# VectorE drains the two shared banks at the head of a group's last V step

## The diff under test

The call of `sum_up(g)` in VectorE's program goes from behind the step's rows to the head of the step.

```diff
             for t in range(AHEAD * GROUP, len(TILES)):
                 kind, g, j = TILES[t]
+                if (kind, j) == ("V", GROUP - 1):
+                    sum_up(g)
                 if t + SPLIT_AHEAD < len(TILES):
                     v_split_lo(t + SPLIT_AHEAD)
...
                 rows(rows_in_segment(t // GROUP, j, GROUP))
-                if (kind, j) == ("V", GROUP - 1):
-                    sum_up(g)
```

## The computation

```python
expert = e1 * PEER_NKEYS + e2              # 8 heads x 16 picks = 128 experts per token
u   = jnp.take(u_tab, it, axis=0)
act = jax.nn.gelu(jnp.einsum('pd,pkd->pk', xt, u)) * gt
vv  = jnp.take(v_tab, it, axis=0)
out = jnp.einsum('pk,pkd->pd', act, vv)
```

## Baseline

| | us |
|---|---|
| median of 3 runs (lowest, highest) | 3846.07 (3841.76, 3855.5) |
| the profiled execution, its own time | 3849.52 |
| span of that execution, first to last instruction | 3847.7 |
| TensorE busy | 3469.6 (90%) |
| VectorE busy | 2644.8 (69%) |
| ScalarE busy | 838.4 (22%) |
| GpSimd busy | 842.1 (22%) |

### Its profile

How to read it: one execution, slowest core, us unless ns; L and a number is a source line. 1 busy time by engine, 2 the same in 40 slices (tenths; PEclk the granted TensorE clock), 3 DMA queues, 4 the chain that set the end, 5 groups by cost and what they waited for, 6 DMA issues and landing times.

```text
span 3847.7 us, 52712 instructions
## 1 busy us (share of the span) xinstructions
PE 3469.6 (90%) x22838; PEld 2940.3 (76%) x22838; DVE 2644.8 (69%) x3298; ACT 838.4 (22%) x1004; POOL 842.1 (22%) x516
## 2 busy tenths in 40 slices
PE   8999998993899976798997889999999999999898
PEld 6889977882788865546886778777778877887787
DVE  3874643799687379945998766666676666776645
ACT  2542223001121001101002422112222221212233
POOL 0000000223311023321221023333343333333300
PEclk9999999996999988899999999999999999999999
DMA  3432234788678777886887488889998988999854
GB/s 126 148 137 80 91 121 185 286 338 311 260 293 296 278 283 281 296 360 257 312 323 299 175 305 351 353 349 363 366 365 334 344 351 349 371 360 354 321 192 175
DMA packets 177255, 1071.69 MB, mean 279 GB/s; under 512 B 16256, under 2 KB 49152, under 8 KB 49408
## 3 DMA queue, kind: packets, MB, share of 16 engines
q0 software_dynamic: 73728, 536.90, 36.2%
q1 hardware_dynamic: 100992, 514.64, 35.8%
q10 hardware_dynamic: 2304, 16.78, 1.1%
HBM read 1047.29 MB, written 20.97 MB: 278 GB/s over the span
## 4 chain that ended last, share of the span: by engine, by line
PE 58%; DVE 23%; DMA 12%; issue 5%; ACT 2%; POOL 0%; DVEq 0%; SPq 0%; POOLq 0%; ACTq 0%
PE bank L882 22%; PE bank L638 12%; DVE gath L1264 7%; DMA gath<-in_peer_v,pick_i 5%; PE bank L660 4%; DMA ring<-in_peer_v 3%; DVE acc L1270 2%; PE bank L634 2%; PE bank L832 2%; PE bank L908 2%; PE bank L910 2%; PE bank L909 2%; PE bank L635 2%; PE bank L636 2%; DMA gath<-in_peer_u,pick_i 1%
## 5 line engine op out<-in xcount | busy, mean ns | idle before, releaser
L638 PE MATMUL bank<-hT,ring 128*128 128x256 f32 (+1 forms) x3680 | 810.9, 380 | 17.6 <-DVE hT L1359 16.2
L638 PEld LDWEIGHTS bank<-hT,ring 128*128 128x128 f32 x3680 | 695.1, 190 | 122.6 <-DVE hT L1359 16.9
L1770 POOL DMA_INDIRECT gath<-in_peer_v,pick_i x256 | 504.5, 1971 | 1056.9 <-DVE acc L1270 1006.0
L1770 POOL DMA_INDIRECT gath<-in_peer_u,pick_i x256 | 337.4, 1318 | 1727.3 <-DVE dots L1264 982.1
L1270 DVE SCALAR_TENSOR_TENSOR acc<-gath,gates,acc 128x2048 f32<-128x2048 f32 x256 | 601.3, 2349 | 86.1 <-DMA gath<-in_peer_v,pick_i 78.3
L882 PE MATMUL bank<-hT,ring 128*128 128x256 f32 x2656 | 598.5, 387 | 43.7 <-DVE S L1725 43.7
L1264 DVE CUSTOM_DVE_ANT_0 gath<-gath,h 128x2048 f32<-128x2048 f32 x256 | 582.8, 2290 | 56.5 <-DMA gath<-in_peer_u,pick_i 50.6
L882 PEld LDWEIGHTS bank<-hT,ring 128*128 128x128 f32 x2656 | 513.0, 194 | 123.4 <-DVE S L1725 47.1
L908 PE MATMUL bank<-S_r,yT_r 128*128 128x512 f32 x1024 | 404.2, 395 | 19.8 <-issue 8.4
L910 PE MATMUL bank<-S_r 128*128 128x512 f32 x1024 | 400.2, 391 | 0.0
L882 PE MATMUL bank<-hT,h 128*128 128x256 f32 x1440 | 328.6, 389 | 38.0 <-DVE S L1725 38.0
(11 more groups left out here) (278 smaller groups left out, 4517.0 us busy)
## 6 DMA issues: line engine op xcount, KB each, us to landing
ring<-in_w_in SPq DMA_DIRECT2D x96, 1024.0 KB, 4.8
ring<-in_peer_uT SPq DMA_DIRECT2D x83, 1024.0 KB, 9.5
ring<-in_peer_v SPq DMA_DIRECT2D x77, 1024.0 KB, 7.8
ring<-in_wq SPq DMA_DIRECT2D x64, 1024.0 KB, 6.3
h<-in_peer_v SPq DMA_DIRECT2D x51, 1024.0 KB, 7.8
h<-in_peer_uT SPq DMA_DIRECT2D x45, 1024.0 KB, 11.4
ring<-in_w_out SPq DMA_DIRECT2D x32, 1024.0 KB, 5.0
gate_scr<-yT ACTq DMA_DIRECT2D x16, 1024.0 KB, 3.9
```

The source lines that it names most:

```text
L638: mm = pe.matmul(banks[i % 4][:, 0:n], ring[:, slot, k * P:(k + 1) * P], rhs(k), start=(k == 0), stop=(k == KT - 1))
L1770: pool.indirect_dma_start(gath[:, slot, :], None, A[("peer_u", "peer_v")[table]], bass.IndirectOffsetOnAxis(ap=pick_i[:, b, k:k + 1], axis ...
```

## Expected

TensorE was bound by waits for the drain, which stood in VectorE's program behind rows waiting for DMA. Waits 67.7 plus clock 25.5 take 93.2 us off 3849.5, giving 3756.3; less 3.5 for the median, 3753 us, range 3732 to 3795.

## Timing with the edit

Change in run time: -2.4%.

The changed kernel takes 3752.73 us (median of 4 runs, 3750.52 to 3759.19) against 3846.09 before: a ratio of 0.9758, 95% interval 0.974 to 0.9775. The profiled execution took 3750.52 us against 3849.52, 99.0 us less, with a span of 3748.7.

What follows compares the result with a forecast made beforehand.

Steps and rivals of the forecast that it cites:

- The drain stands behind rows that wait for gathers: VectorE at V segment ends: the drain is late behind rows waiting for DMA; TensorE waits 13 times, 81.7 us.
- Waits left, 14 us in all: TensorE's drain waits at V1, V3, V4, V7, V8, V11 and V12 stay, 0.7 to 3.05 us each; six others go.
- The clock, 25.5 us: U segments after drain waits: 35.0 us lost to the lower clock, less five remaining waits at 1.9 us each.
- The sum: 67.7 us of waits plus 25.5 of clock, 93.2 us: profiled execution 3756.3, median 3.5 lower, 3753 us.
- Rows and gathers catch up in the U segment: VectorE's idle time ahead of the gelu's first half, 13.8 us, shrinks to 5 to 9 and still absorbs passed rows.
- DMA: U and V pairs shorten from 108.7 to 101.5 us, needing 380 instead of 355 GB/s, which DMA can give.
- V13 and V14 for nothing: Drains there go ahead of a low part of a V tile; counted as nothing, at worst 2 x 2 us.
- The first rival: DMA gives part back: rows at V ends come 2.5 us later, gain 53 us, 3793 us; chance 0.18.
- The second: No change: DMA keeps up only 355 GB/s over a pair, time stays at 3846 us; chance 0.05.
- The third: Slower: TensorE stops for low parts of V tiles late in V segments, 33 us lost, 3879 us; chance 0.03.
- The fourth: Everything goes: rows stay on time, no drain wait left, 117 us gained, 3730 us; chance 0.04.

Runs made afterwards that it cites:

- the two partial kernels: Drain first only at V2, V5 and V12, or only at the ten other ends, otherwise the kernel before: 3815.99 us and 3787.9 us.
- rows dealt anew: Kernel before, drain behind the rows, the same 256 rows dealt one a step in V and 1.46 in U segments: 3766.54 us, ratio 0.9796.
- one row more: Changed kernel with the drain ahead of the last row of the step before the last V tile's: 3739.4 us, ratio 0.9724 to the kernel before.

## Afterwards

### Why the prediction was right, step by step

The cause and the waits came as forecast; the clock's term was mis-sized, and the room in VectorE's idle time was in part thinner than stated.

*The drain stands behind rows that wait for gathers.* Shown: the waits go where the drain goes first, at just the ends where it does (the two partial kernels), and they also go when the gathers come on time (rows dealt anew).

*Waits left, 14 us in all.* 13.4 were left. By ends 0.40 instead of 1.3 (V3), 2.23 instead of 2.8 (V7), 2.60 instead of 3.05 (V11), 1.86 instead of 0.7 (V12), the rest within 0.21; so the total is closer than its parts. The rule holds: at each of the seven the end of the last row plus 0.74 us is the start of the U segment. What moved is when the rows land.

*The clock, 25.5 us.* This is the term that was mis-sized: it was 29.7. The five waits of 1.9 to 3.05 us were to cost 1.9 us each. Of the six of 1.86 to 2.60 that came, only those at V1 (2.26) and V11 (2.60) did, 1.95 and 1.74 us. Behind the other four the clock stayed at 1.00 and the U segment takes 55.5 us, no more than U13, which has no wait ahead of it.

*The sum.* The waits gave 68.3 us instead of 67.7 and the clock 29.7 instead of 25.5. So the profiled execution came out at 3750.5 and not 3756.3. The 3.5 us taken off for the median did not hold either: the median now lies 2.2 us above that execution. The two errors cancel, and that the median hits 3753 us so closely is luck.

*Rows and gathers catch up in the U segment.* Right in effect, the waits for V tiles did not grow in all. But the cover was in part thinner than the 5 to 9 us forecast. The idle time ahead of the gelu's first half is 6.0 to 7.9 us in seven of the thirteen U segments, 10.15 in U3, and only 1.3 to 3.4 in U5, U6, U8, U9 and U12. The forecast took the 13.8 us of U4 for all; in U6, U9 and U12 it had been 10.7, 8.9 and 7.2. In U5 the rows behind the drain waited 3.75 and 2.60 us for gathers, and this was left:

```profile
2551.51 0.69 DVE L1663 SCALAR_TENSOR_TENSOR w2a<-w2a,S 128x512 f32<-128x512 f32 x1 [2.14 <-ACT w2a L1165]
```

*DMA.* 381 GB/s against the 380 worked out, and room for 402. Going by bytes and not by the busy share was right: the share is now 0.97, and with the loads added in the U segments it is 1.00 at the same kernel time. The Trainium skill's 358 GB/s per core ("DMA: Bandwidth & Descriptors", "Specifications") is passed by a mean of 402 over 1216 us, so the measurement decides here.

*V13 and V14 for nothing.* Line 1699 is waited for 3.2 us before and after. (24 x 0.23 is 5.5 and not 5.4 us; nothing hangs on it.)

The first rival needed rows half a gather (2.5 us) later at the ends; the latest, at V12, was 1.2 us later than worked out. The second falls with 381 GB/s after the change and 402 with the added loads. The third did not come without loads added in the V segments. The fourth was the near miss: it comes with one row more (98.8 us a pair) or gathers on time, and V tiles then take part of it back.

### What to carry to other kernels

When the chain leads from a wait back to an instruction that needs nothing itself, ask what stands in front of it in its engine's program; the gain of going first is read at each place as the later of two ends, the work that hides it and the instruction still ahead of it. Ask also whether what stands in front could be on time: here dealing out the rows anew brought nearly the same without any change of order. Count the clock's loss behind each wait as a term of its own (here 30 of 99 us), and before trusting the gain, look in which segment the transfers have room to follow.

### What was not expected of the hardware

The length of a pause between 1.8 and 3 us did not settle whether the clock falls. In the first profile of the changed kernel 2.23 us at V7 left U10 at 55.54 us; in the second one 2.23 us at V1 made U4 57.12 and 2.98 us at V11 left U14 at 55.53. The granted clock was 0.59 from 2434 to 2436 us and 1.00 from 3448 to 3452:

```profile
2432.35 57.12 PE bank L882 x256
...
3447.08 55.53 PE bank L882 x256
```

The Trainium skill, page "TensorE: Matmul & The Clock Gate", section "What's actually happening", says that the monitor behind the clock looks at activity in windows that run freely; a pause's place would then count beside its length, which these rows fit and do not prove.
